# One encoder kernel, two rows of its schedule moved: GpSimd's rotary step one tile earlier, VectorE's row maxima ahead of the weights

## The chip, the cores and the metric

The kernel runs on one core of a Trainium2 chip. The metric is the device time of one execution in microseconds (us). The core has five engines that run their own instruction streams and wait for one another by semaphores: TensorE (PE, matmuls), VectorE (DVE), ScalarE (ACT), GpSimd (POOL) and SyncE (SP, which here only issues transfers). All measured times below are of this one core.

## The reference

Two layers of a bidirectional encoder on a sequence of 512 and a width of 1024, in float32. In each layer one normed input `h` goes through one wide projection; its columns feed three token mixers, their gate paths and the merge gates:

```python
h = rms_norm(x, norm_g)
proj = jnp.einsum('bsd,dc->bsc', h, w_in)
(a_q, a_k, a_v, a_g, a_lf, a_lb,
 b_q, b_k, b_v, b_g,
 c_q, c_k, c_v, c_g, merge) = jnp.split(proj, split_points(), axis=-1)
...
qb = apply_rope(b_q ...); kb = apply_rope(b_k ...)     # mixer B, 4 heads of 2 x 64
s = jnp.einsum('bhtqd,bhtkd->bhtqk', qblk, k) * scale
p = jax.nn.softmax(s, axis=-1)
w = p[:, :, 0] - lam * p[:, :, 1]
o = jnp.einsum('bhqk,bhke->bhqe', w, v)
...
qc = apply_rope(c_q ...); kc = apply_rope(c_k ...)     # mixer C, 8 heads of 64, dilated windows
...
y = jnp.stack([y_a, y_b, y_c], axis=2)
z = jnp.einsum('bsgw,gwd->bsgd', y, w_branch)
mixed = jnp.sum(jax.nn.sigmoid(merge) * z, axis=2)
x = x + jnp.einsum('bsd,de->bse', mixed, w_out)
```

Mixer A is a chunked gated linear attention in both directions. After the two layers a final `rms_norm` follows.

## The kernel before, in words

**Tiling.** The sequence of 512 lies along the free dimension. A layer runs four groups (`i`, one head of A, one head pair of B, two heads of C each), and then the branch and the output projections. Every matmul with weights is done in three products, since a float32 weight tile is split into a high part `wh` and a low part `wl`, and `h` into `hh` and `hl`: `product` (L930) issues high by high, high by low and low by high for each of the eight k-steps of a tile, so a tile is 24 matmuls of 128x512.

**The split of the weights.** SyncE loads a weight tile of 512 KB into one of three slots of `raw_w`. GpSimd's `split` rounds it to `wh` (L380, one instruction over 128x1024) and subtracts to `wl` (L385, two over 128x512). TensorE's `arrived` waits for the count of splits, so TensorE takes the tiles in the order in which GpSimd splits them, and a tile that comes late holds everything behind it on TensorE. The 17 tiles of a group come in the order three value tiles, `a`, `bq`, `bk`, `cq`, `ck`, `ag`, `bg`, `cg`, `m0` to `m5` (the merge gates).

**TensorE's order in a group.** It projects up to `bg` in full. The attention of B and C follows in twelve units `u`: 0 to 3 are the four query blocks of B, each with the scores of its two softmaxes (`scores(p)`, L1036 and L1037, four matmuls into the banks `score0` and `score1`), 4 to 11 those of C. Between their steps `fill(n)` runs n k-steps of the remaining projections (`cg`, then `m0` to `m5`), to cover the time in which the other engines work on the softmax. `turn_weights(u)` (L1044) transposes the weights `w` of unit u; it waits until VectorE has written them. The first part of the order is `scores(0)`, `fill(4)`, `scores(1)`, `fill(5)`, A's output in `obank` (L1063, L1066), `turn_weights(0)`, and then for u from 1 to 3 `scores(u + 1)`, `fill(5)`, for u = 1 the mean of squares (L1075), `turn_weights(u)`. The first `fill(5)` holds the last four k-steps of `cg` and the first of `m0`.

**VectorE's part.** `row_max(j)` takes the negative row maximum of score j, straight from PSUM for B (L794), with the mask added for C (L800). `weights(u)` scales the exponentials of unit u to `w`: for B a reciprocal (L829), a small multiply (L831), a full-width multiply (L832) and a full-width multiply-add (L834), for C a reciprocal and one multiply (L839, L841). ScalarE's `exp(j)` waits for `row_max(j)` and, from j = 4, for the weights that free its buffer. L851 reads A's output out of `obank`, once ScalarE has squared it (L622). `silu` (L777) finishes a gate.

**GpSimd's rotary step.** C's queries and keys are rotated on GpSimd: it waits for `swapped`, the eight transfers that exchange the halves of each head (four for B, and then four for C, which ScalarE issues in `swap_halves("ck")`), and runs three instructions over 128x1024 (L407, L408, L411). ScalarE's `high_parts(1)` (L540) then makes the high parts of C, and GpSimd the low parts (`low_parts`, L318, two instructions) ahead of the split of `m2`.

**What sets the order.** Nothing is scheduled by a program: each engine's stream stands in the code as written out, and the engines meet only at the semaphores. An engine that waits holds all that stands behind it.

Of the kernel before, what the change touches and what calls it, by code (L numbers as in the profile page):

```python
# [40 lines left out]
UNIT_TILES = TILES[4:]  # L41
# [78 lines left out]
def freed_by(u):  # L120

    return 4 if u < 3 else T[UNIT_TILES[u - 3]] + 1
# [22 lines left out]
def build(nc, x_d, w_d, par_d, up_d, fin_d, cos_d, sin_d, lmask_d, cmask_d, gmask_d, ident_d, out_d, gate_d, xkeep_d):  # L145
    with ExitStack() as ctx:
# [174 lines left out]
        def apart(eng):  # L321


            eng.sem_inc(s_passed.sem, 1)
# [44 lines left out]
        def _(pool):  # L369
# [18 lines left out]
            with pool.Fori(0, DEPTH) as L:  # L388
# [10 lines left out]
                def tiles(i):  # L399
                    G = L * NG + i  # L400
                    grp = Chain(pool, pool_grp, G)
                    for u in range(3, GU):
                        if u == 3 + UNIT_TILES.index("m1"):

                            pool.wait_ge(*swapped.at(G, 2 * 64))
                            apart(pool)
                            grp.did(pool.tensor_tensor(raw[:, :, :], raw[:, :, :], cos[:, :].unsqueeze(1).to_broadcast([P, 2, S]), ALU.mult))  # L407
                            grp.did(pool.tensor_tensor(rot[:, :, :], rot[:, :, :], sin[:, :].unsqueeze(1).to_broadcast([P, 2, S]), ALU.mult))  # L408
                            grp.last()
                            apart(pool)  # L410
                            pool.tensor_tensor(raw[:, :, :], raw[:, :, :], rot[:, :, :], ALU.add).then_inc(c_rotated.sem, 1)  # L411
                        if u == 3 + UNIT_TILES.index("m2"):


                            pool.wait_ge(*qk_high.at(G, 4))
                            pool.wait_ge(*split_done.at(L, i * GU + (u + 1)))
                            apart(pool)
                            grp.did(low_parts(pool, raw, 1, 0))
                            grp.last()
                            apart(pool)  # L420
                            low_parts(pool, raw, 1, 1).then_inc(c_parts.sem, 1)
                            pool.wait_ge(*c_parts.at(G, 1))
                        before = [t for t in range(u) if SLOT[t] == SLOT[u]]

                        split(L, i, 1 + u, SLOT[u], i * NT + (1 + (freed_by(before[-1]) if before else 0)))
# [245 lines left out]
        def _(dve):  # L671
# [22 lines left out]
            with dve.Fori(0, DEPTH) as L:  # L694
# [33 lines left out]
                with dve.Fori(0, NG) as i:  # L728
# [45 lines left out]
                    def silu(k, name):  # L774

                        dve.wait_ge(*tanh_done.at(G, k + 1))
                        free(dve.scalar_tensor_tensor(sg[:, k, :], sg[:, k, :], 1.0, proj[T[name] % 2][:, :], ALU.add, ALU.mult))  # L777
# [13 lines left out]
                    def row_max(j):  # L791
                        dve.wait_ge(*score_done.at(G, j + 1))
                        if j < 8:
                            dve.tensor_reduce(negmax[:, j:j + 1], score[j % 2][:, :], AX_X, ALU.max, negate=True).then_inc(max_ready.sem, 1)  # L794
                        else:
                            b = (j - 8) // 2
                            if j >= 10:
                                dve.wait_ge(*exp_done.at(G, j - 1))
                            apart(dve)
                            dve.tensor_tensor_reduce(sneg[:, j % 2, :], score[j % 2][:, :], lmask[:, S - P - P * b:2 * S - P - P * b], -1.0, 3.0e38,  # L800
                                                     ALU.add, ALU.min, negmax[:, j:j + 1]).then_inc(max_ready.sem, 1)
# [39 lines left out]
                            dve.tensor_scalar(w[:, u % 2, :], probs[:, j % 4, :], rs[:, j:j + 1], None, ALU.mult).then_inc(w_ready.sem, 1)  # L841

                    dve.wait_ge(*b_parts.at(G, 1))
                    row_max(2)
                    row_max(3)
                    weights(0)
                    for u in range(1, 4):
                        weights(u)
                        if u == 1:
                            dve.wait_ge(*sq_done.at(G, 1))  # L850
                            dve.scalar_tensor_tensor(y[:, i, :], obank[:, :], sc[:, 3:4], sg[:, 0, :], ALU.mult, ALU.mult).then_inc(y_read.sem, 1)  # L851
                        row_max(2 * u + 2)
                        row_max(2 * u + 3)
                        if u == 1:
                            silu(2, "cg")
                    weights(4)
                    row_max(10)
                    dve.wait_ge(*sq_done.at(G, 2))
                    dve.scalar_tensor_tensor(y[:, NG + i, :], obank[:, :], sc[:, 4:5], sg[:, 1, :], ALU.mult, ALU.mult).then_inc(y_read.sem, 1)
                    for u in range(5, 12):  # L860
                        weights(u)
                        if u < 10:
                            row_max(u + 6)
                        if u == 8:
                            dve.wait_ge(*r_done.at(G, 1))
                            dve.wait_ge(*y_read.at(G, 2))
                            grp.did(dve.tensor_tensor(y[:, i, :], y[:, i, :], rr[:, 0, :], ALU.mult))
                            dve.tensor_tensor(y[:, NG + i, :], y[:, NG + i, :], rr[:, 1, :], ALU.mult).then_inc(ab_normed.sem, 1)
# [376 lines left out]
```

## Time and profile before

| what | value |
|---|---|
| median of 3 runs | 1273.82 us (1273.72 to 1275.54) |
| the profiled execution | 1273.72 us, of which the traced span is 1271.5 us |
| PE busy | 1226.7 us, 96% of the span |
| POOL busy | 841.9 us, 66% |
| DVE busy | 652.6 us, 51% |
| ACT busy | 421.4 us, 33% |
| mean granted TensorE clock | 0.989 of full speed |

The busy share of TensorE is a modelled one, since matmuls overlap: a matmul of 128x512 is shown with some 390 ns, while the starts of two in a row are some 227 ns apart. For how fast TensorE gets through its stream the distances of the starts count, which the chain of waits gives. A layer's four groups start some 122 us apart. "G0" to "G7" below are the eight groups in order of time (G0 to G3 in the first layer, G4 to G7 in the second); G1 runs from 159.8 to 281.8 us.

### The profile page before, as it was taken

Reading aid. Unit: us, or ns where it says so; the run is one execution under the profiler, and the core shown is the slowest. Engines: PE = TensorE matmul, PEld = TensorE weight load, DVE = VectorE, ACT = ScalarE, POOL = GpSimd, SP = SyncE. Lnnn points to the kernel's source line nnn. Section 1 sums busy time; section 2 is a strip of 40 time slices with the busy share of each in tenths; the row PEclk is TensorE's granted clock in tenths of the full one; section 3 lists DMA queues with packets and bytes.
Section 4 is the critical chain, followed back from the end, with each engine's and each line's share of the span. In section 5 each row is a group of like instructions: output and inputs, shape, how many; then the busy total and the mean of one; then the engine's idle time right before and its main releaser. Section 6 shows DMA issues by size and latency. Waiting matters only on the chain.

```text
span 1271.5 us, 18600 instructions
## 1 busy us (share of the span) xinstructions
PE 1226.7 (96%) x5836; PEld 985.1 (77%) x5836; DVE 652.6 (51%) x991; ACT 421.4 (33%) x753; POOL 841.9 (66%) x602
## 2 busy tenths in 40 slices
PE   3999999999999999999979999999999999999996
PEld 1888788778877887788858878887888788877884
DVE  6257334632652374677343843384248315738743
ACT  3414532443245235300142354245324531450002
POOL 6488548745873676678847763876297638866880
PEclk8999999999999999999989999999999999999998
DMA  7152315331432233374233332333243325235621
GB/s 292 42 161 88 119 49 148 102 114 53 128 118 99 98 107 118 117 258 162 88 136 100 108 102 91 115 99 105 79 140 94 106 74 165 82 116 192 228 77 67
DMA packets 51927, 150.59 MB, mean 118 GB/s; under 512 B 6576, under 2 KB 8112, under 8 KB 51376
## 3 DMA queue, kind: packets, MB, share of 16 engines
q1 hardware_dynamic: 29376, 106.72, 24.8%
q10 hardware_dynamic: 22512, 43.40, 11.2%
q8 instruction: 18, 0.29, 0.1%
q14 instruction: 21, 0.17, 0.0%
HBM read 114.45 MB, written 18.87 MB: 105 GB/s over the span
## 4 chain that ended last, share of the span: by engine, by line
PE 94%; DVE 3%; issue 2%; ACT 0%; DMA 0%; POOL 0%; DVEq 0%; ACTq 0%; POOLq 0%
PE proj L930 55%; PE proj L988 11%; PE turn L1111 4%; PE turn L1044 3%; PE score L1111 3%; PE score L1036 2%; PE score L1037 2%; PE mbank L1052 2%; PE obank L1052 2%; PE mbank L1111 2%; PE obank L1111 2%; DVE six L692 1%; PE obank L1066 1%; PE score L1004 1%; PE obank L1063 1%
## 5 line engine op out<-in xcount | busy, mean ns | idle before, releaser
L385 POOL TENSOR_TENSOR wl<-raw_w,wh 128x512 fp32r<-128x512 f32 x356 | 505.1, 1439 | 33.2 <-POOL wh L380 33.2
L380 POOL TENSOR_SCALAR wh<-raw_w 128x1024 fp32r<-128x1024 f32 x178 | 219.1, 1231 | 302.1 <-PE proj L988 136.7
L930 PE MATMUL proj<-hh,wh 128*128 128x512 f32 x1024 | 405.8, 396 | 0.4 <-DVE big L904 0.4
L930 PE MATMUL proj<-hh,wl 128*128 128x512 f32 x1024 | 400.3, 391 | 0.0
L930 PE MATMUL proj<-hl,wh 128*128 128x512 f32 x1024 | 399.4, 390 | 0.0
L930 PEld LDWEIGHTS proj<-hh,wl 128*128 128x128 f32 x1024 | 192.2, 188 | 41.7
L930 PEld LDWEIGHTS proj<-hh,wh 128*128 128x128 f32 x1024 | 192.3, 188 | 40.8 <-issue 1.2
L930 PEld LDWEIGHTS proj<-hl,wh 128*128 128x128 f32 x1024 | 192.5, 188 | 38.7
L988 PE MATMUL proj<-wh,hh 128*128 128x384 f32 x256 | 87.2, 341 | 0.1
L760 DVE TENSOR_TENSOR group<-big,group 128x512 f32<-128x512 f32 x24 | 36.8, 1585 | 97.5 <-ACT big L531 97.5
L988 PE MATMUL proj<-wh,hl 128*128 128x384 f32 x256 | 85.6, 334 | 0.0
L988 PE MATMUL proj<-wl,hh 128*128 128x384 f32 x256 | 85.6, 334 | 0.0
L609 ACT ACTIVATE big<-turn 128x512 f32<-128x512 f32 x96 | 56.3, 595 | 84.7 <-PE turn L1044 84.7
L462 ACT ACTIVATE six<-big 128x512 f32<-128x512 f32 x24 | 14.4, 626 | 208.6 <-DVE big L904 208.5
L800 DVE CUSTOM_DVE_ANT_0 six<-score,lmask 128x512 f32<-128x512 f32 x64 | 43.3, 685 | 78.1 <-PE score L1037 78.0
L601 ACT ACTIVATE six<-score,negmax 128x512 f32<-128x512 f32 x64 | 43.5, 684 | 62.7 <-DVE negmax L794 62.7
L1036 PE MATMUL score<-yh 128*128 128x512 f32 x128 | 59.6, 466 | 0.0
L318 POOL TENSOR_TENSOR yh<-big,yh 64x1024 fp32r<-64x1024 f32 x16 | 38.1, 2379 | 30.3 <-ACT yh L540 28.9
L1044 PEld LDWEIGHTS turn<-ident,w 128*128 128x128 f32 x384 | 46.8, 141 | 13.8 <-issue 4.3
L988 PEld LDWEIGHTS proj<-wh,hh 128*128 128x128 f32 x256 | 48.0, 188 | 11.7 <-ACT group L505 6.1
L1044 PE MATMUL turn<-ident,w 128*128 128x128 f32 x384 | 56.4, 273 | 0.0
L601 ACT ACTIVATE six<-six,negmax 128x512 f32<-128x512 f32 x64 | 45.9, 718 | 28.5 <-DVE negmax L800 23.1
(162 smaller groups left out, 1758.3 us busy)
## 6 DMA issues: line engine op xcount, KB each, us to landing
raw_w<-weights SPq DMA_DIRECT2D x178, 512.0 KB, 3.3
gate_scratch<-gstage ACTq DMA_DIRECT2D x48, 256.0 KB, 2.0
six<-gate_scratch ACTq DMA_DIRECT2D x16, 768.0 KB, 5.1
big<-big ACTq DMA_DIRECT2D x64, 128.0 KB, 3.6
yh<-yh ACTq DMA_DIRECT2D x64, 128.0 KB, 2.4
x_scratch<-big SPq DMA_DIRECT2D x2, 2048.0 KB, 8.6
big<-x_scratch SPq DMA_DIRECT2D x2, 2048.0 KB, 9.9
big<-x_t SPq DMA_DIRECT2D x4, 512.0 KB, 5.8
```

Of the source, the lines that this page charges most:

```text
L318: return eng.tensor_tensor(yh[other, q_of(n, head):low_of(n, head) + 1:4, :], t[own, 0:2, :], yh[own, q_of(n, head):high_of(n, head) + 1:2 ...
L380: pool.tensor_scalar(wh[:, slot, :, :], src, 1.0, 1.0, ALU.mult, ALU.mult).then_inc(pool_high.sem, 1)
L385: ins = pool.tensor_tensor(wl[:, slot, half, :], src[:, half, :], wh[:, slot, half, :].bitcast(F32), ALU.subtract)
L601: act.activation(probs[:, j % 4, :], src, ACT.Exp, bias=negmax[:, j:j + 1], scale=k, accum_out=sums[:, j:j + 1]).then_inc(exp_done.sem, 1)
L609: act.activation((wt if u < 4 or u % 2 == 0 else wt1)[:, :, q:q + P], turn[u % 2][:, :].rearrange("p (k q) -> p k q", k=QB), ACT.Copy).the ...
L800: dve.tensor_tensor_reduce(sneg[:, j % 2, :], score[j % 2][:, :], lmask[:, S - P - P * b:2 * S - P - P * b], -1.0, 3.0e38, ALU.add, ALU.mi ...
L930: last = pe.matmul(dst, a[:, slot, k, :], b[:, k, :], start=(k == 0 and a is wh and b is hh), stop=(k == KT - 1 and a is wl))
L988: last = pe.matmul(proj[b % 2][:, 0:3 * P], a[:, k, P * b:P * b + P], c[:, 0:3, k, :], start=(k == 0 and n == 0), stop=(k == KT - 1 and n ...
L1036: pe.matmul(score[head][:, :], yh[:, q_of(n, head), q], yh[:, high_of(n, head), :], start=True, stop=False)
L1044: last = pe.transpose(turn[u % 2][:, P * k:P * k + P], w[:, u % 2, P * k:P * k + P], ident[:, :])
L1052: last = pe.matmul(dst, v[:, k, cols], weights[:, k, :], start=(k == 0), stop=(k == QB - 1))
L1111: last = pe.matmul(zbanks[zt % 6][:, :], a[:, SLOT[c % BRANCH_SLOTS], n, :], (yl if is_low else yh)[:, b, :], start=(k == 0 and a is wh an ...
```

## The change

Two orders are changed. On GpSimd the three rotary instructions of C, with their wait for the swapped halves, are issued ahead of the split of `m0` instead of ahead of the split of `m1`. On VectorE, in each unit of the attention, the row maxima of the next scores come ahead of the weights of this unit instead of behind them; the read of A's output (`y[:, i, :]`) comes behind `weights(0)` instead of behind `weights(1)`. No instruction is added or removed.

```diff
@@ tiles(i), GpSimd
                     for u in range(3, GU):
-                        if u == 3 + UNIT_TILES.index("m1"):
+                        if u == 3 + UNIT_TILES.index("m0"):
                             pool.wait_ge(*swapped.at(G, 2 * 64))
...
@@ VectorE
                     dve.wait_ge(*b_parts.at(G, 1))
-                    row_max(2)
-                    row_max(3)
-                    weights(0)
-                    for u in range(1, 4):
+                    for u in range(4):
+                        row_max(2 * u + 2)
+                        row_max(2 * u + 3)
                         weights(u)
-                        if u == 1:
+                        if u == 0:
                             dve.wait_ge(*sq_done.at(G, 1))
                             dve.scalar_tensor_tensor(y[:, i, :], obank[:, :], sc[:, 3:4], sg[:, 0, :], ...).then_inc(y_read.sem, 1)
-                        row_max(2 * u + 2)
-                        row_max(2 * u + 3)
                         if u == 1:
                             silu(2, "cg")
+                    row_max(10)
                     weights(4)
-                    row_max(10)
...
                     for u in range(5, 12):
-                        weights(u)
                         if u < 10:
                             row_max(u + 6)
+                        weights(u)
```

On VectorE, in the first units of a group, there stood behind the end of `weights(0)` (L834) the whole of `weights(1)` (L829 to L834), then the read of `obank` and the row maxima 4 and 5 (L794):

```order
L834 SCALAR_TENSOR_TENSOR w<-six,rs,w 128x512
L829 RECIPROCAL rs<-sums 128x2
L93 REGISTER_ALU
L831 TENSOR_SCALAR rs<-rs,sc 128x1
L832 TENSOR_SCALAR w<-six,rs 128x512
L93 REGISTER_ALU
L834 SCALAR_TENSOR_TENSOR w<-six,rs,w 128x512
L850 ISA
L851 ISA
L851 SCALAR_TENSOR_TENSOR y<-obank,sc,group 128x512
L792 REGISTER_ALU
L794 TENSOR_REDUCE negmax<-score 128x1
```

From the same place on, in the changed kernel (where the read of `obank` is line 850):

```order
L834 SCALAR_TENSOR_TENSOR w<-six,rs,w 128x512
L849 ISA
L850 ISA
L850 SCALAR_TENSOR_TENSOR y<-obank,sc,group 128x512
L792 REGISTER_ALU
L794 TENSOR_REDUCE negmax<-score 128x1
L792 REGISTER_ALU
L794 TENSOR_REDUCE negmax<-score 128x1
L829 RECIPROCAL rs<-sums 128x2
L93 REGISTER_ALU
L831 TENSOR_SCALAR rs<-rs,sc 128x1
L832 TENSOR_SCALAR w<-six,rs 128x512
```

The read of `obank` and two row maxima now stand between the weights of units 0 and 1.

On GpSimd, around the tile `m0`, its split (L380, L385) stood ahead of the wait (L405) and the rotary instructions, and the split of `m1` behind them:

```order
L380 TENSOR_SCALAR wh<-raw_w 128x1024
L381 ISA
L385 TENSOR_TENSOR wl<-raw_w,wh 128x512 x2
L405 ISA
L407 TENSOR_TENSOR big<-big,cos 128x1024
L408 TENSOR_TENSOR big<-big,sin 128x1024
L93 ISA
L411 TENSOR_TENSOR big<-big 128x1024
L378 ISA
L380 TENSOR_SCALAR wh<-raw_w 128x1024
```

In the changed kernel:

```order
L405 ISA
L407 TENSOR_TENSOR big<-big,cos 128x1024
L408 TENSOR_TENSOR big<-big,sin 128x1024
L93 ISA
L411 TENSOR_TENSOR big<-big 128x1024
L377 ISA
L378 ISA
L380 TENSOR_SCALAR wh<-raw_w 128x1024
L381 ISA
L385 TENSOR_TENSOR wl<-raw_w,wh 128x512 x2
```

The split of `m0` now stands behind the wait and the three rotary instructions, directly ahead of the split of `m1`.

## Rows read from the trace of the kernel before

**Rows 1.** The profile's page: busy time of each engine; engines in the chain that ended last.

```profile
PE 1226.7 (96%) x5836; PEld 985.1 (77%) x5836; DVE 652.6 (51%) x991; ACT 421.4 (33%) x753; POOL 841.9 (66%) x602
...
PE 94%; DVE 3%; issue 2%; ACT 0%; DMA 0%; POOL 0%; DVEq 0%; ACTq 0%; POOLq 0%
```

**Rows 2.** The chain that ended last, in order of time: start us, us, what; G0, G7.

```profile
101.78 3.45 PE proj L930 x15
...
1087.25 3.45 PE proj L930 x15
```

**Rows 3.** The same chain in G1.

```profile
223.71 3.45 PE proj L930 x15
...
229.78 0.45 PE turn L1044 x4
...
235.45 0.44 PE turn L1044 x4
...
236.81 3.44 PE proj L930 x15
...
272.02 0.44 PE turn L1044 x4
```

**Rows 4.** Waits of POOL, whole span: us in total, times, longest us.

```profile
POOL big L407 <- DMA big<-big: 18.9, 8, 3.4
```

**Rows 5.** Timeline of POOL in G1: start us, us, instruction xcount [idle before].

```profile
215.90 2.89 POOL L407 TENSOR_TENSOR big<-big,cos 128x1024 f32<-128x1024 f32 x1 [2.30 <-DMA big<-big]
...
221.34 2.40 POOL L411 TENSOR_TENSOR big<-big 128x1024 f32<-128x1024 f32 x1 [0.18 <-POOL big L408]
223.71 1.05 POOL L380 TENSOR_SCALAR wh<-raw_w 128x1024 fp32r<-128x1024 f32 x1
224.94 2.54 POOL L385 TENSOR_TENSOR wl<-raw_w,wh 128x512 fp32r<-128x512 f32 x2 [0.18 <-POOL wh L380]
231.10 2.39 POOL L318 TENSOR_TENSOR yh<-big,yh 64x1024 fp32r<-64x1024 f32 x1 [3.62 <-ACT yh L540]
233.67 2.36 POOL L318 TENSOR_TENSOR yh<-big,yh 64x1024 fp32r<-64x1024 f32 x1 [0.18 <-POOL yh L318]
```

**Rows 6.** Timeline of POOL, the rotary step's last instruction in G0.

```profile
100.40 2.41 POOL L411 TENSOR_TENSOR big<-big 128x1024 f32<-128x1024 f32 x1 [0.18 <-POOL big L408]
```

**Rows 7.** The same in G7.

```profile
1084.59 2.40 POOL L411 TENSOR_TENSOR big<-big 128x1024 f32<-128x1024 f32 x1 [0.18 <-POOL big L408]
```

**Rows 8.** Timeline of DVE in G1, units 0 to 3, and the weights of unit 9.

```profile
226.61 1.29 DVE L794 TENSOR_REDUCE negmax<-score 128x1 f32<-128x512 f32 x2
...
228.26 0.48 DVE L832 TENSOR_SCALAR w<-six,rs 128x512 f32<-128x512 f32 x1
228.77 0.75 DVE L834 SCALAR_TENSOR_TENSOR w<-six,rs,w 128x512 f32<-128x512 f32 x1
...
231.59 0.75 DVE L851 SCALAR_TENSOR_TENSOR y<-obank,sc,group 128x512 f32 x1 [0.56 <-ACT group L622]
232.25 1.28 DVE L794 TENSOR_REDUCE negmax<-score 128x1 f32<-128x512 f32 x2
...
234.85 1.47 DVE L832 TENSOR_SCALAR w<-six,rs 128x512 f32<-128x512 f32 x1
236.35 0.75 DVE L834 SCALAR_TENSOR_TENSOR w<-six,rs,w 128x512 f32<-128x512 f32 x1
...
239.62 1.39 DVE L832 TENSOR_SCALAR w<-six,rs 128x512 f32<-128x512 f32 x1
241.05 1.42 DVE L834 SCALAR_TENSOR_TENSOR w<-six,rs,w 128x512 f32<-128x512 f32 x1
...
269.14 0.15 DVE L839 RECIPROCAL rs<-sums 128x1 f32<-128x1 f32 x1
```

**Rows 9.** Timeline of PE at the end of the first layer.

```profile
639.60 1.12 PE L922 MATMUL mbank<-six,mean 128*128 128x512 f32 x2 [1.84 <-DVE six L686]
```

**Rows 10.** Busy time in stretches: length, PE, PEld, DVE, ACT, POOL, granted clock, DMA.

```profile
640.00:645.00 5.00, 1.58 (x4) 0.38 (x2) 1.13 (x6) 3.34 (x5) 1.88 (x2) 1.00 0.99 348
```

## The prediction

> **What bounds the kernel now.** I read the page first. TensorE is busy for 96% of the span, and in the chain that ended last it holds 94% [rows 1]: what ends the kernel is TensorE's stream, and another engine counts only where TensorE waits for it. So I took the chain in order of time. In G1, between the first `fill(5)` and the transposes of unit 1, piece follows piece without a hole: 15 matmuls of 128x512 take 3.45 us, a distance of 0.230 us, and the transposes of a unit take 0.44 to 0.45 us [rows 3]. Inside a group no engine keeps TensorE waiting. The change adds and removes no instruction, so it can gain only what TensorE waits for there, which is nearly nothing, and it can lose wherever something comes later than TensorE asks for it. The work is to set, for each thing the two moves delay, its new end against the time at which TensorE wants it.
>
> **The rotary step ahead of m0's split (GpSimd).** In all eight groups GpSimd reaches the rotary step before the swapped halves are there: 18.9 us of waiting for that transfer in eight times, up to 3.4 us [rows 4]. In G1 it waits 2.30 us, starts at 215.90 and is through at 223.71, where the split of m1 begins at once [rows 5]. A start that is set by a transfer doesn't come earlier by moving the step up the queue. So the rotary step stays where it is, and the split of m0, which was done ahead of this wait, now comes behind it. A split costs 1.05 us, a gap of 0.18 us and 2.54 us, 3.77 in all [rows 5], and m0 would be ready at 227.48. TensorE wants m0 as the last three matmuls of the `fill(5)` that starts at 223.71, behind twelve of `cg`: at 223.71 + 12 x 0.230 = 226.47 [rows 3]. That is 1.01 us late. In G0 the rotary step ends at 102.81 [rows 6], the split would at 106.58, and m0 is wanted at 101.78 + 2.76 = 104.54 [rows 2]: 2.04 us late. In G7 it ends at 1086.99 [rows 7], the split at 1090.76, against 1087.25 + 2.76 = 1090.01 [rows 2]: 0.75 us. These are the first two and the last of eight; the other five lie between 0.75 and 1.1 us. With 0.9 us for each of the seven the first term alone is 2.0 + 7 x 0.9 = 8.3 us.
>
> One thing could soften it: the load of m3, which SyncE issues when m0 is split, no longer runs beside the swap. How much sooner the swap then lands no row shows. It is bounded by nothing on one side and by the whole wait of 2.30 us on the other [rows 5]; I take 0.2 us, since that load starts when most of the swap is under way, and leave it in the rounding. What the move could bring is an earlier rotated C, and nobody can use it: GpSimd's own next step on it starts at 231.10, held by ScalarE's high parts and not by the rotation that was over at 223.71 [rows 5].
>
> **The second effect of that move: m1's split lies beside weights(0).** Before, GpSimd was idle from 227.48 to 231.10 [rows 5], and in that hole VectorE made the weights of unit 0, with L832 in 0.48 and L834 in 0.75 us. Beside a working GpSimd the same L832 took 1.47 and 1.39 us and L834 up to 1.42 [rows 8]. Now m1's split fills 227.48 to 231.25. weights(0) starts its L832 at 228.26 and would end between 229.5 and 228.26 + 1.47 + 1.42 = 231.15; the transposes of unit 0 want it at 229.78 [rows 3]. That is 0 to 1.4 us late, but this isn't added to m0's 1.0 us: TensorE has already slipped by that much. Both together I put at 1.05 us a group, since either of them alone gives about this.
>
> **Row maxima ahead of the weights (VectorE).** This is the larger risk. Before, weights(1) was done ahead of the read of `obank` at 231.59, 3.9 us before its transposes at 235.45 [rows 3, 8]. Now it stands behind the read of `obank`, which waits for ScalarE's square and starts at 231.59 however early VectorE gets there, and behind row maxima 4 and 5, which end at 232.25 + 1.28 = 233.53 [rows 8]. From the end of a pair of maxima to L832 it is 228.26 - 227.90 = 0.36 us. So L832 starts at 233.9. Alone, L832 and L834 take 1.23 us and end at 235.1, in time. But there GpSimd runs the low parts of C: two instructions of 2.39 and 2.36 us from 231.10 to 236.03 [rows 5], and, with m1's split in front, up to 1 us later. If each of VectorE's two is held behind one of those, L834 ends only at some 237.0 + 0.75 = 237.8. TensorE wants it at 235.45 + 1.05 = 236.5. So the added lateness lies between nothing (it has 1.4 us to spare) and 1.3 us. I take 0.8: the nearest rows are L832 in 1.47 us beside this very L318 and 1.39 beside a split, never 0.48 while GpSimd works.
>
> What the trace shows of this (L832 at 1.47 instead of 0.48 beside L318, the maxima of L794 at 1.28 and 1.29 with and without GpSimd at work [rows 8]) bears on a rule of the Trainium skill, SBUF — State Buffer, section Who interferes with whom: the pair of ports that VectorE and GpSimd share is locked for a whole instruction, a tensor_scalar in its fast mode or an operation with two SBUF inputs is blocked by it, a tensor_reduce is not. By that rule the change puts what can't be blocked first and what can be blocked beside L318, and weights(1) would be late by its full 1.3 us instead of 0.8, 4 us more over the kernel. The row of 241.05, L834 at 1.42, agrees with it; the row of 236.35, L834 at 0.75, shows that it happens only when GpSimd is working.
>
> Units 2 and 3 repeat this with less. From the end of the scores to the wanted transposes TensorE gives 3.44 us (a `fill(5)`) [rows 3]. VectorE needs the second maximum (0.64) with a step before it, 0.36, and then 1.23 us alone or 1.39 + 1.42 = 2.81 beside GpSimd [rows 8]: 2.3 to 3.9 us. So each is between 1.1 us early and 0.5 us late. In G1 of before both were made beside GpSimd in part (2.25 and 2.85 us). I take 0.2 us each, 0.4 a group. Their maxima come sooner for unit 3, and TensorE doesn't wait for those.
>
> Units 4 to 11 have cover. The tightest is unit 9, whose weights start at 269.14, behind the long normalisation of y, and are wanted at 272.02 [rows 3, 8]. A row maximum of C in front of them is one instruction of some 0.7 us (half of a pair's 1.28), and a slow multiply 1.5: together 2.35 us with the reciprocal, against 2.88. Cost nothing; if that cover went it would be some 0.5 us a group.
>
> Short waits don't cost clock: TensorE sat idle for 1.84 us at 637.8 and the stretch that follows was granted 1.00, the full 2.4 GHz level [rows 9, 10]; all waits above are about that long or shorter.
>
> **Sum.** A group: 1.05 + 0.8 + 0.4 = 2.25 us. G0 has the late m0 of 2.04 us, which takes up most of its late weights: 0.5 us more than the others. 8 x 2.25 + 0.5 = 18.5 us. The profiled execution took 1273.72 us, 0.1 under the median of the runs shown, so 1273.7 + 18.5 = 1292 us.
>
> **The rivals.**
> - Only m0 is late. VectorE finds gaps in GpSimd's work, as at 236.35 [rows 8], and TensorE's slip at m0 covers weights(1) to (3). Against it: L318 is nearly 5 us long with a gap of 0.18 us. 8.3 us: 1282 us.
> - Everything collides: both weights instructions are held in every unit. 1.4 + 1.3 + 2 x 0.5 = 3.7 us a group, 29 us: 1303 us. For it: unit 3 shows both slow [rows 8].
> - The swap lands early enough that m0 is in time, and only the weights are late. Late weights(1) against an unmoved 235.45: 236.03 + 0.75 = 236.8, 1.35 us, and 0.2 for the rest, 12 us: 1286 us.
> - Not slower. The place is the swap's end. If without m3's load beside it it lands 1.0 us sooner (2.0 in G0), m0 is in time, L318 is not pushed back, and if VectorE then gets in ahead of the second L318 weights(1) ends by 235.45. The price is then nothing, 1274 us. A gain would have to come out of the pace of the matmuls, where the two pieces of 15 differ by 0.01 us [rows 3]; over the 168 of a group's fillers that is 0.1 us, 1 us in all: 1273. It needs two lucky landings in every group, and the decisive point is 1.0 us of 2.30.
>
> **How the numbers follow.** The forecast gets 0.57, only m0 0.15, everything collides 0.12, only the weights 0.09, not slower 0.07, of which 0.03 is a gain. A measurement of this kernel tells 0.2% (2.5 us) from no change. Slower is 0.57 + 0.15 + 0.12 + 0.09 = 0.93, within 0.2% 0.04, faster 0.03. The forecast's own spread, from the ends of its terms at half weight, is 1286 to 1298. For 8 in 10 the range reaches down over the case of m0 alone, to 1280, and up to 1301, which leaves out the far half of the colliding case and the unchanged one.
>
> **What would show it.** In the profile after: waits of TensorE that end by POOL's L385 (m0) at the first `fill(5)`, near 1 us, 2 in G0; L407 still starting right behind the transfer at the same distance from the group's start; the weights' L832 and L834 in units 0 and 1 longer than 0.48 and 0.75 us, and waits of L1044 for them, the longest in unit 1. A group's distance goes from 122 to 124.2 us. It would be wrong if L407 started over 1 us earlier in the group, or if L834 of unit 1 ended before its transposes are due, or if TensorE's clock fell inside a group.

## The result, and the profile after

The changed kernel takes 1296.67 us (median of 4 runs, 1296.06 to 1297.77), the kernel before 1273.99 us in the same comparison: 1.0174 times, 95% interval 1.016 to 1.0187. That is 22.7 us slower; 18.5 were forecast. The profiled execution took 1297.32 us with a span of 1295.3.

The page of the changed kernel, its parts on busy time and on the chain that ended last:

```profile
PE 1232.5 (95%) x5836; PEld 983.1 (76%) x5836; DVE 649.4 (50%) x991; ACT 421.5 (33%) x753; POOL 826.0 (64%) x602
...
PE 69%; DVE 11%; issue 8%; DMA 4%; POOL 3%; ACTq 2%; ACT 2%; DVEq 0%; POOLq 0%
```

TensorE's busy time hardly moved against [rows 1], and its share of the chain fell from 94% to 69%: the chain now leaves TensorE in every group. Where it leaves is in the waits of TensorE, which inside a group had none before (us in total, times, longest):

```profile
PE turn L1041 <- DVE w L834: 9.2, 17, 0.9
PE proj L927 <- POOL wl L385: 8.1, 8, 1.2
```

Both are new. The first is the transposes waiting for the weights of B (17 times: for units 1 and 2 in every group, and for unit 0 in G7), the second the first matmul on m0 waiting for its split, once in each of the eight groups.

The timeline of POOL in G1, which starts at 162.80 (the columns are those of [rows 5]):

```profile
218.89 2.41 POOL L407 TENSOR_TENSOR big<-big,cos 128x1024 f32<-128x1024 f32 x1 [7.69 <-DMA big<-big]
...
224.28 2.41 POOL L411 TENSOR_TENSOR big<-big 128x1024 f32<-128x1024 f32 x1 [0.18 <-POOL big L408]
226.65 1.06 POOL L380 TENSOR_SCALAR wh<-raw_w 128x1024 fp32r<-128x1024 f32 x1
227.89 2.53 POOL L385 TENSOR_TENSOR wl<-raw_w,wh 128x512 fp32r<-128x512 f32 x2 [0.18 <-POOL wh L380]
...
231.62 3.04 POOL L385 TENSOR_TENSOR wl<-raw_w,wh 128x512 fp32r<-128x512 f32 x2 [0.18 <-POOL wh L380]
234.84 2.40 POOL L318 TENSOR_TENSOR yh<-big,yh 64x1024 fp32r<-64x1024 f32 x1 [0.18 <-POOL wl L385]
237.41 2.44 POOL L318 TENSOR_TENSOR yh<-big,yh 64x1024 fp32r<-64x1024 f32 x1 [0.18 <-POOL yh L318]
```

The rotary step starts 56.1 us into the group, as it did at 215.90 of a group that began at 159.75 [rows 5]: at 56.15. GpSimd got there early and now waits 7.69 us instead of 2.30 for the same transfer. The rest of the stream is one block: the splits of m0 and m1 and the two low-part instructions, from 226.65 to 239.85 with gaps of 0.18 us at most, where before it was idle from 227.48 to 231.10.

The timeline of DVE in G1:

```profile
231.88 1.64 DVE L834 SCALAR_TENSOR_TENSOR w<-six,rs,w 128x512 f32<-128x512 f32 x1
234.95 0.75 DVE L850 SCALAR_TENSOR_TENSOR y<-obank,sc,group 128x512 f32 x1 [1.43 <-ACT group L622]
235.62 1.28 DVE L794 TENSOR_REDUCE negmax<-score 128x1 f32<-128x512 f32 x2
...
237.13 0.48 DVE L832 TENSOR_SCALAR w<-six,rs 128x512 f32<-128x512 f32 x1
237.65 2.75 DVE L834 SCALAR_TENSOR_TENSOR w<-six,rs,w 128x512 f32<-128x512 f32 x1
...
243.14 1.20 DVE L832 TENSOR_SCALAR w<-six,rs 128x512 f32<-128x512 f32 x1
244.38 1.41 DVE L834 SCALAR_TENSOR_TENSOR w<-six,rs,w 128x512 f32<-128x512 f32 x1
...
249.22 0.75 DVE L834 SCALAR_TENSOR_TENSOR w<-six,rs,w 128x512 f32<-128x512 f32 x1
```

L834, which takes 0.75 us where GpSimd is idle, took 1.64 in unit 0 (231.88, beside m1's split), 2.75 in unit 1 (237.65, until the second L318 was over) and 1.41 in unit 2. The read of `obank` and the maxima kept their 0.75 and 1.28 us. The last row is unit 3, made while GpSimd waited, in 0.75 again.

The timeline of PE in G1, first the start of m0 and then that of the transposes of unit 1:

```profile
230.58 0.49 PE L927 MATMUL proj<-hh,wh 128*128 128x512 f32 x1 [1.02 <-POOL wl L385]
```

```profile
240.45 0.66 PE L1041 MATMUL turn<-ident,w 128*128 128x128 f32 x4 [0.64 <-DVE w L834]
```

To see the slip and not only the wait, I set the starts of TensorE's matmuls against the start of their group. This table is worked out from the timelines of PE: G2 of each kernel, us from the group's first matmul; the last column is the distance to the next group. "A's output" is the first matmul into `obank`, right behind m0's first k-step.

| kernel | A's output | transposes 0 | transposes 1 | transposes 2 | transposes 3 | next group |
|---|---|---|---|---|---|---|
| before | 67.23 | 69.86 | 75.55 | 80.34 | 85.13 | 121.95 |
| after | 68.68 | 71.30 | 77.76 | 83.15 | 87.99 | 124.80 |
| rotary step alone | 68.45 | 71.07 | 76.73 | 82.21 | 87.29 | 124.11 |
| maxima alone | 67.25 | 69.87 | 77.41 | 82.77 | 87.62 | 124.44 |
| maxima alone, GpSimd kept away | 67.22 | 69.85 | 75.53 | 80.39 | 85.22 | 122.04 |
| both, m0 wanted later | 66.89 | 70.72 | 77.54 | 82.94 | 87.78 | 124.59 |
| both, GpSimd kept away | 68.41 | 71.03 | 76.69 | 81.48 | 86.31 | 123.15 |
| rotary step alone, GpSimd kept away | 68.49 | 71.11 | 76.79 | 81.59 | 86.38 | 123.20 |
| before with few low parts | 67.30 | 69.93 | 75.59 | 80.39 | 85.43 | 122.25 |
| maxima ahead from unit 2 on | 67.24 | 69.87 | 75.53 | 81.28 | 86.13 | 122.91 |

Row "after" minus row "before": 1.45 us at m0, 0.77 more at unit 1 (2.21), 0.60 more at unit 2 (2.81), next to nothing from unit 3 on (2.86, 2.85). The eight groups make up nearly all of the 23.8 us between the two spans.

G7 is the exception. It lost 3.7 us, because there the transposes of unit 0 waited too. The timelines of DVE and POOL, 68.5 us into G7:

```profile
1111.79 1.57 DVE L832 TENSOR_SCALAR w<-six,rs 128x512 f32<-128x512 f32 x1
```

```profile
1111.80 2.68 POOL L385 TENSOR_TENSOR wl<-raw_w,wh 128x512 fp32r<-128x512 f32 x2 [0.18 <-POOL wh L380]
```

In the other groups m1's first L385 started 0.13 to 0.51 us behind this L832, which then took 0.48 to 0.60 us. In G7 the rotary step had started 0.16 to 0.55 us sooner in the group than in the others, since its transfer had landed sooner, and L385 started 0.02 us behind L832. So the group with the earliest transfer became the slowest.

### The profile page after: what moved, and what is told of

It is laid out like the page before. It is cut to its first block, busy times and chain, and to the rows that moved or that the text cites. A ratio compares the mean times of both kernels' runs of the same rounds, so it can differ in the third digit from the quotient of the medians.

```text
span 1295.3 us, 18600 instructions
## 1 busy us (share of the span) xinstructions
PE 1232.5 (95%) x5836; PEld 983.1 (76%) x5836; DVE 649.4 (50%) x991; ACT 421.5 (33%) x753; POOL 826.0 (64%) x602
## 4 chain that ended last, share of the span: by engine, by line
PE 69%; DVE 11%; issue 8%; DMA 4%; POOL 3%; ACTq 2%; ACT 2%; DVEq 0%; POOLq 0%
PE proj L927 35%; PE proj L985 11%; DMA big<-big 4%; PE turn L1108 3%; PE turn L1041 3%; PE score L1108 3%; DVE w L834 3%; PE mbank L1049 2%; PE obank L1049 2%; ACTq L569 2%; PE mbank L1108 2%; PE obank L1108 2%; POOL big L408 1%; PE score L1034 1%; PE score L1033 1%
## 5 line engine op out<-in xcount | busy, mean ns | idle before, releaser
L385 POOL TENSOR_TENSOR wl<-raw_w,wh 128x512 fp32r<-128x512 f32 x356 | 497.2, 1417 | 33.3 <-POOL wh L380 33.3
L380 POOL TENSOR_SCALAR wh<-raw_w 128x1024 fp32r<-128x1024 f32 x178 | 210.4, 1182 | 326.5 <-PE proj L927 143.0
L601 ACT ACTIVATE six<-score,negmax 128x512 f32<-128x512 f32 x64 | 43.5, 685 | 55.4 <-DVE negmax L794 55.2
L407 POOL TENSOR_TENSOR big<-big,cos 128x1024 f32<-128x1024 f32 x8 | 20.1, 2507 | 61.7 <-DMA big<-big 61.7
L765 DVE TENSOR_TENSOR big<-big,cos 128x1024 f32<-128x1024 f32 x8 | 14.8, 1846 | 79.1 <-DMA big<-big 79.1
```

Of the source, the lines that this page charges most:

```text
L380: pool.tensor_scalar(wh[:, slot, :, :], src, 1.0, 1.0, ALU.mult, ALU.mult).then_inc(pool_high.sem, 1)
L385: ins = pool.tensor_tensor(wl[:, slot, half, :], src[:, half, :], wh[:, slot, half, :].bitcast(F32), ALU.subtract)
L601: act.activation(probs[:, j % 4, :], src, ACT.Exp, bias=negmax[:, j:j + 1], scale=k, accum_out=sums[:, j:j + 1]).then_inc(exp_done.sem, 1)
```

## The experiments

Each kernel is compared with the kernel before, timed beside it on the same chip. "Slip" is how much later a start lies in its group than in the kernel before.

### The two moves apart, and the late units apart

Rotary step alone:

```diff
-                        if u == 3 + UNIT_TILES.index("m1"):
+                        if u == 3 + UNIT_TILES.index("m0"):
```

> Only the rotary step is moved ahead of the split of m0; VectorE's order is that of before. Theory (two delays that share one slip): TensorE waits only for m0, some 1.1 us a group with a slow start after it, 1.3 us in all, as in the changed kernel's G1; weights(0) beside m1's split is covered by that slip, and weights(1), still ahead of the read of obank, is in time. 8 x 1.3 = 10.5 us: 1284 to 1285 us. Rival (the rotary move is what makes the weights late, by pushing m1's split and the low parts into VectorE's way): waits of the transposes for L834 appear here as well, and the time is near the changed kernel's, 1290 us or more.

Measured: 1294.57 us (1292.29 to 1297.25), ratio 1.0158 (1.0138 to 1.0178), 20 us slower. Waits of TensorE:

```profile
PE proj L930 <- POOL wl L385: 7.1, 8, 1.0
PE score L1036 <- ACT six L601: 5.9, 8, 1.8
...
PE turn L1044 <- DVE w L834: 1.5, 2, 0.7
```

The theory as I put it falls: the wait for m0 is there as expected, 1.0 to 1.5 us of slip in seven groups (1.7 in G0, 0.3 of it from ahead of m0), but the time is twice it. The transposes hardly wait (twice, for unit 0 in G1 and G7), so the rival as worded doesn't hold either, though its cause does. The wait sits at a place neither named: `scores(3)` waits for ScalarE's exponentials. The timeline of DVE in G1 shows why:

```profile
234.03 2.30 DVE L832 TENSOR_SCALAR w<-six,rs 128x512 f32<-128x512 f32 x1
236.36 2.80 DVE L834 SCALAR_TENSOR_TENSOR w<-six,rs,w 128x512 f32<-128x512 f32 x1
239.08 0.74 DVE L851 SCALAR_TENSOR_TENSOR y<-obank,sc,group 128x512 f32 x1
239.74 1.27 DVE L794 TENSOR_REDUCE negmax<-score 128x1 f32<-128x512 f32 x2
```

And ScalarE's first exponential of unit 2, in the timeline of ACT:

```profile
240.45 0.69 ACT L601 ACTIVATE six<-score,negmax 128x512 f32<-128x512 f32 x1 [3.96 <-DVE negmax L794]
```

In G1 weights(1) sat beside both low-part instructions: L832 2.30 us, L834 2.80 (in the groups other than G1 and G7 L832 met the end of m1's split, 1.18 us, and L834 the first of the two, 2.80). It was still in time for its own transposes, but in VectorE's old order the read of `obank` and the maxima 4 and 5 stand behind it. Those maxima came at 239.74, their exponentials ended at 241.8, and `scores(3)` needs the banks that these read. In six groups this cost 0.9 to 1.0 us on top of m0 up to the transposes of unit 3; they lost 2.1 to 2.6 us in all. G1 and G7 lost 4.0: 1.0 at m0, 0.9 at the transposes of unit 0, where m1's split had held L832 for 1.5 us, and 2.0 at `scores(3)`.

Maxima alone (VectorE's part of the change; GpSimd as before):

> Only VectorE's row maxima are ahead of the weights (with the read of obank behind weights(0)); GpSimd's order is that of before, and m0 is in time. Theory: weights(1) starts its L832 at 233.9 in G1's times, is held by the second L318 until 236.03 and ends near 236.9, 1.4 us late; with the slow start behind it 1.6, and unit 2 adds some 0.5: 2.1 us a group, 17 us, 1291 us. With the rotary step alone at 10.5 the parts then sum to more than the 22.7 us of both, since the slip at m0 covers part of weights(1). Rival (the weights are late only because the rotary move pushed the splits): no wait of L1041 over 0.3 us, 1279 us or less.

Measured: 1298.43 us (1296.36 to 1299.79), ratio 1.0189 (1.0172 to 1.0206), 24 us slower. Waits of TensorE:

```profile
PE turn L1041 <- DVE w L834: 18.0, 15, 2.5
```

The mechanism is the expected one, in place and in cause; the rival falls, since m0 is in time and m1's split doesn't move. The size is missed by 7 us: the group takes 2.5 us more, not 2.1, G3 and G7 lose 4.8 and 4.4. The timelines of DVE and POOL in G1:

```profile
234.07 0.75 DVE L850 SCALAR_TENSOR_TENSOR y<-obank,sc,group 128x512 f32 x1 [2.06 <-ACT group L622]
234.74 1.28 DVE L794 TENSOR_REDUCE negmax<-score 128x1 f32<-128x512 f32 x2
...
236.26 2.55 DVE L832 TENSOR_SCALAR w<-six,rs 128x512 f32<-128x512 f32 x1
238.84 0.75 DVE L834 SCALAR_TENSOR_TENSOR w<-six,rs,w 128x512 f32<-128x512 f32 x1
```

```profile
236.16 2.35 POOL L318 TENSOR_TENSOR yh<-big,yh 64x1024 fp32r<-64x1024 f32 x1 [0.18 <-POOL yh L318]
```

L832 waited for the second L318 to end (238.51) and took 2.55 us, and L834 came only behind it, 0.75 us: 239.6, that is 77.4 us into the group, where the transposes were wanted at 75.5. I had put the end of L832 at the end of that L318; it came 0.3 us behind it, and with it L834. In G3 and G7 L834 was held as well, by the first instruction of m2's split (1.61 us), so that unit 1 was 2.7 us late and not 1.9, and TensorE had waited for 2.54 us there.

Then, in these two groups, TensorE's clock fell. Busy time in a stretch of G3 (length, PE, PEld, DVE, ACT, POOL, clock, DMA share, GB/s):

```profile
488.90:492.30 3.40, 2.96 (x9) 2.57 (x10) 1.78 (x4) 0.82 (x2) 3.36 (x3) 0.50 0.17 39
```

The granted clock was 0.50, the 1.2 GHz level, for 3.4 us; in G7 it was the same at 1123.7. Half the clock over 3.4 us is worth up to 1.7 us. In G3 and G7 the slip grew by 2.1 and 1.7 us behind unit 1, in the other groups by 0.6. By an estimate from these figures 2.6 us of the 24, and 3.4 at most, are clock and not VectorE's order. Another 1.0 us went between the layers, where the granted clock was 0.50 for 10.2 us against 6.8 in the kernel before; no run takes that apart.

The parts alone cost 20 and 24 us (some 21 by the estimate without the clock), both together 22.7. They don't add up at all, which no step of the forecast said so strongly.

Row maxima ahead of the weights in units 4 to 11 alone:

```diff
-                    weights(4)
                     row_max(10)
+                    weights(4)
...
                     for u in range(5, 12):
-                        weights(u)
                         if u < 10:
                             row_max(u + 6)
+                        weights(u)
```

> Row maxima ahead of the weights in units 4 to 11 alone; units 0 to 3 and GpSimd as before. Theory: all of it lies under cover (unit 9, the tightest, has some 0.5 us left): the same time as before within 0.2%, 1273 to 1276 us, and no wait of TensorE for L841. Rival: units 6 to 9 lose their cover beside the splits of m4 and m5: a wait of 0.3 to 0.6 us in one unit of each group, 2.5 to 5 us, 1277 to 1279 us.

Measured: 1274.26 us (10 runs, 1273.77 to 1275.97), ratio 1.0001 (0.9992 to 1.0011). No wait of TensorE for L841, and the distances of G1 to G6 are those of before to 0.06 us. The cover of the late units is enough; all of the loss is in units 0 to 3.

### GpSimd kept away from the weights

The maxima alone, with GpSimd kept away from weights(1):

```diff
-                            grp.did(low_parts(pool, raw, 1, 0))
+                            grp.did(few_low_parts(pool, raw, 1, 0))
...
-                            low_parts(pool, raw, 1, 1).then_inc(c_parts.sem, 1)
+                            few_low_parts(pool, raw, 1, 1).then_inc(c_parts.sem, 1)
                             pool.wait_ge(*c_parts.at(G, 1))
+                            pool.wait_ge(*w_ready.at(G, 2))
```

> As the maxima alone, but GpSimd is kept away from weights(1): its two low-part instructions of C cover 16 columns instead of 512 (the rest of the low parts is left out of the computation; their buffer is zeroed once at the start), and it begins the split of m2 only when weights(1) is done. Theory (the hold by GpSimd makes weights(1) late, not its place in the order): L832 and L834 of unit 1 take 0.48 and 0.75 us, the transposes of unit 1 don't wait, and what is left is unit 2 beside m2's split, 0.3 to 0.7 us a group: 1276 to 1280 us. Rival (the order alone makes it late: the read of obank and two maxima in front): unit 1 waits as in the maxima alone, 1289 us or more.

`few_low_parts` takes 16 columns of each low part instead of 512, so this kernel leaves out the rest of C's low parts.

Measured: 1278.41 us (1276.28 to 1279.09), ratio 1.0029 (1.0018 to 1.004). The timeline of DVE in G1, L840 and L842 being the old L832 and L834:

```profile
234.66 0.48 DVE L840 TENSOR_SCALAR w<-six,rs 128x512 f32<-128x512 f32 x1
235.18 0.75 DVE L842 SCALAR_TENSOR_TENSOR w<-six,rs,w 128x512 f32<-128x512 f32 x1
...
239.31 1.66 DVE L842 SCALAR_TENSOR_TENSOR w<-six,rs,w 128x512 f32<-128x512 f32 x1
```

Unit 1 took 0.48 and 0.75 us, in the same order of instructions, and its transposes started at 75.53 us of the group, exactly as before. VectorE's order was untouched and GpSimd's work beside it was gone, so the place in the order alone isn't what costs; it costs because it is beside GpSimd. Unit 2 (239.31, L842 at 1.66 beside m2's split) was late by 0.05 us in most groups, less than the 0.3 to 0.7 expected, and by 0.9 in G3 and G7. What is left of the difference in the profiled execution is 0.7 us at G0's first scores, 0.1 to 0.3 us each in G4 to G6, and 1.2 us between the layers, where the granted clock was 0.50 for 10.2 us as in the maxima alone.

Both moves, with the same two edits on GpSimd:

> The changed kernel, with the low parts of C cut to 16 of 512 columns (the rest is left out of the computation, the buffer zeroed once) and the split of m2 begun only behind weights(1). Theory: the slip at m0 of 1.35 to 1.45 us stays and covers weights(0) beside m1's split; weights(1) takes 1.23 us and is no longer late; unit 2 adds 0 to 0.3. 8 x 1.5 = 12 us and the 1 to 4 us that the maxima alone with a free port had over the kernel before: 1287 to 1290 us. Rival (with everything shifted, the order of VectorE is late of itself): 1295 us.

Measured: 1287.05 us (1284.39 to 1287.61), ratio 1.0092 (1.0075 to 1.0109). Waits of TensorE:

```profile
PE proj L935 <- POOL wl L392: 7.4, 8, 1.0
...
PE turn L1049 <- DVE w L842: 1.3, 2, 0.7
```

As expected, and m0's slip stays, with 1.0 to 1.4 us for the 1.35 to 1.45 expected. In G0 and G4 the slip is 2.3 and 2.8 us, but 1.0 and 1.5 of it were there ahead of m0 (in G4 the granted clock was 0.50 for 3.4 us at the group's start). But for G5, where m1's split held L832 of unit 0 for 1.57 us, the transposes of units 1 to 3 follow at the old distances: of the 22.7 us, some 10 were held weights.

The rotary step alone, with few low parts, and the split of m1 begun only behind weights(1) (besides what the diffs above show):

```diff
+                        if u == 3 + UNIT_TILES.index("m1"):
+                            pool.wait_ge(*w_ready.at(G, 2))
                         if u == 3 + UNIT_TILES.index("m2"):
```

> The rotary step alone ahead of m0's split, VectorE's order as before, the low parts of C cut to 16 columns, and the split of m1 begun only behind weights(1). Theory (new, after the rotary step alone took 20 us and not 10.5): what it costs beyond the wait for m0 is that m1's split and the low parts hold weights(0) and (1), behind which the read of obank and the row maxima 4 and 5 stand, for whose exponentials scores(3) waits. With GpSimd kept away these are in time, only m0's 1.2 to 1.45 us a group are left: 1284 to 1287 us, and no wait of L1036 for ScalarE's L601. Rival (the rest comes from ScalarE or from the swap's transfers): the same 1292 to 1295 us.

Measured: 1285.31 us (1284.15 to 1286.0), ratio 1.0082 (1.0065 to 1.0099). The one new wait of TensorE that is over 1 us in total:

```profile
PE proj L939 <- POOL wl L392: 7.9, 8, 1.2
```

No wait for L601 is left. So the rotary step costs 10 to 11 us by m0 alone (the slip is 1.1 to 1.6 us in all groups but the first, 2.0, of which 0.8 was there ahead of m0), and the 9 us that it cost beyond that came from the held weights. This is what the missed expectation of the first experiment had open.

The control for these three, the kernel before with few low parts:

> Control: the kernel before with the low parts of C cut to 16 columns (left out otherwise) and the buffer zeroed once at the start. All theories: TensorE has no wait inside a group to lose or gain, so the time is that of before, 1273 to 1276 us, but for what the zeroing costs at the start (under 1 us).

Measured: 1278.38 us (1277.83 to 1280.78), ratio 1.0036 (1.0021 to 1.005). All theories missed this: leaving work out made the kernel 4.2 us slower. The wait is

```profile
PE score L1043 <- DMA yh<-yh: 1.6, 6, 0.5
```

`scores(4)` waits for the copies of C's parts. Beside it the busy time of the same stretch of G1, 76.2 to 81.2 us into the group (length, PE, PEld, DVE, ACT, POOL, clock, DMA share, GB/s), first of the control, then of the kernel before:

```profile
237.00:242.00 5.00, 4.82 (x24) 3.77 (x23) 3.91 (x8) 2.22 (x6) 4.02 (x4) 1.00 0.53 157
```

```profile
236.00:241.00 5.00, 5.00 (x26) 4.12 (x25) 3.94 (x7) 2.25 (x6) 4.38 (x5) 1.00 0.22 52
```

The transfers moved 157 instead of 52 GB/s there. With short low parts GpSimd splits m2 4 us sooner, so SyncE loads the next tile of 512 KB sooner, beside the copies. That the one delays the other is read from these rows; no run took the load alone away. In the three kernels above the wait in front of m1's or m2's split keeps that load later, and in the table their unit 3 follows unit 2 by 4.8 us as before, and only the control's by 5.0, so the control is no exact base for them; the table of starts is what their verdicts rest on. In these four kernels 0.6 to 0.9 us is lost at the first scores of G0, where A's masked scores came later. G0 of the runs without this edit lies 0 to 0.4 us behind there. That wasn't followed up.

### One slip or a sum

Both moves, with one k-step of the fillers moved on TensorE:

```diff
                     scores(1)
-                    fill(5)
+                    fill(4)
...
                         scores(u + 1)
-                        fill(5)
+                        fill(6 if u == 1 else 5)
```

> The changed kernel with one filler k-step moved on TensorE: fill(4) behind scores(1) and fill(6) in unit 1, so that m0 is first wanted after the transposes of unit 0 and its wait goes. Theory (the delays share one slip; the latest of them, weights(1), sets it): the wait for POOL's L385 is gone, but the transposes of unit 1 still start at about 77.6 us of the group, because weights(1) does; the group stays near 124.7 us and the time at 1294 to 1297 us. Rival (the delays add up): each group loses its 1.35 us at m0, 11 us in all, 1286 us.

Measured: 1298.81 us (1295.65 to 1301.41), ratio 1.0191 (1.0168 to 1.0214). The wait for L385 is gone, and the one for the weights has grown from 9.2 us in 17 times to

```profile
PE turn L1041 <- DVE w L834: 14.3, 23, 2.0
```

In the table A's output is at 66.89, earlier than before the change, and the transposes of unit 1 are at 77.54 all the same. What was taken away at m0 came back at the transposes of unit 0, which waited 0.95 us for weights held beside m1's split (L834 at 1.64). Taking the delay of 1.45 us away bought 0.2 us a group. The time is 1.8 us above what was expected, since one group of the profiled execution (G4) lost 2.8 us more than the others: m1's split held L832 of unit 0 there, TensorE waited for 2.03 us, and the granted clock then was 0.50 for 3.4 us. So the delays don't add: unit 1 starts when its weights are there, however TensorE spent the time until then.

The maxima ahead of the weights from unit 2 on, unit 1 and all ahead of it as before (the diff is against the changed kernel; GpSimd's part is as before too):

```diff
-                    for u in range(4):
+                    row_max(2)
+                    row_max(3)
+                    weights(0)
+                    weights(1)
...
+                    row_max(4)
+                    row_max(5)
+                    silu(2, "cg")
+                    for u in range(2, 4):
                         row_max(2 * u + 2)
                         row_max(2 * u + 3)
                         weights(u)
```

> As the maxima alone, but weights(0), weights(1), the read of obank, the maxima 4 and 5 and the silu stand in the order of before; the maxima are ahead of the weights from unit 2 on. Theory: unit 1 is on time; weights(2) now starts behind the maxima 6 and 7, at 78.6 us of the group, beside m2's split, takes 2.0 to 2.7 us with its reciprocal, and ends at 80.8 to 81.3 against the transposes wanted at 80.33: 0.5 to 1.0 us late and 0.2 for the slow start, unit 3 adds at most 0.3. 0.7 to 1.3 us a group, 1280 to 1284 us. Rival (unit 1 carries all of the loss and units 2 and 3 are late only as its followers): no wait of L1041 over 0.2 us, 1276 us or less.

Measured: 1281.93 us (1281.4 to 1283.18), ratio 1.0059 (1.0042 to 1.0076).

```profile
PE turn L1045 <- DVE w L834: 6.1, 8, 0.8
```

The timeline of DVE in G1, units 2 and 3:

```profile
237.62 1.29 DVE L794 TENSOR_REDUCE negmax<-score 128x1 f32<-128x512 f32 x2 [2.29 <-PE score L1038]
...
239.15 1.34 DVE L832 TENSOR_SCALAR w<-six,rs 128x512 f32<-128x512 f32 x1
240.53 1.66 DVE L834 SCALAR_TENSOR_TENSOR w<-six,rs,w 128x512 f32<-128x512 f32 x1
...
245.11 1.01 DVE L832 TENSOR_SCALAR w<-six,rs 128x512 f32<-128x512 f32 x1
```

As expected: unit 2 beside m2's split takes 1.34 and 1.66 us and is 0.8 to 0.95 us late in every group. So of the 2.5 us that the maxima alone cost in most groups, 1.0 is unit 2 on its own and 1.5 is what putting unit 1 last adds. Another 1.0 us of the profiled execution went between the layers, where the granted clock was again 0.50 for 10.2 us.

## Why the prediction was right, point by point

- **What bounds the kernel.** Right. TensorE had no wait inside a group, and all of the loss is new waits there. The busy share of TensorE fell by one point while the time rose by 1.8%: it would not have shown it.
- **The rotary step doesn't start earlier.** Right in G1 to 0.06 us; in G0 it did start 0.9 us sooner, more than the 0.2 us taken.
- **m0 is late.** The mechanism was right, the size short: the slip was 1.33 us in G1 against 1.01 forecast for it, and 1.45 in G2. The profile shows 1.02 us of idle there, yet the next matmuls are 1.33 late. The shown end of a matmul lies 0.16 us behind the slot in which the next could start (0.39 us shown at a distance of 0.23), and the first matmul after a wait keeps 0.33 us to the next.
- **weights(0) beside m1's split is covered by m0's slip.** Right in seven groups of the changed kernel: L834 took 1.64 to 1.69 us and the transposes of unit 0 didn't wait. In G7 L832 was held as well and they did, 0.9 us more. And the 1.05 us a group can't be read as the price of the rotary step: alone it cost 20 us, because VectorE's old order puts the maxima behind the held weights. The prediction weighed that move only with the new order behind it.
- **weights(1) beside the low parts.** 0.8 us forecast, 0.79 and 0.77 measured in G1 and G2; L834 ended at 240.40 behind the second L318, as described. With GpSimd away it was in time. That the size fits is partly luck: 0.8 was picked between 0 and 1.3, and it takes off a slip of TensorE at m0 that was itself 0.3 short. And the reason given, that L832 is never 0.48 us while GpSimd works, did not hold: L832 took 0.48 to 0.51 us in seven groups and L834 2.75.
- **Units 2 and 3.** 0.4 us forecast, 0.6 measured, all of it in unit 2; unit 3 was free, since TensorE's slip had let GpSimd run dry by then.
- **Units 4 to 11 cost nothing.** Right, and shown alone.
- **Short waits don't cost clock.** Right for the changed kernel, whose longest wait inside a group was 1.2 us: the granted clock was 1.00 in all eight groups. But the row read for it stops short: behind the 640 to 645 us of [rows 10], in which TensorE was busy for 1.58 us, the granted clock was 0.50 from 645.4 to 652.2. And inside a group, waits of 2.54 us in the maxima alone and 2.03 us with m0 wanted later came with 3.4 us at 0.50 that began between 0.4 us before and 1.3 us behind the end of the wait.
- **G0 0.5 us above the others.** Wrong, without much weight: its m0 slipped by 1.44 us and not 2.04, since its swap landed 0.9 us sooner in the group, and it lost 2.9 us at the transposes of unit 3 like the others (2.65 to 2.9). The one that lost more was G7, 3.7 us, for the reason shown above.
- **The sum.** The terms mis-sized are m0 (0.3 to 0.4 us a group short) and unit 2 (0.2 short): some 0.55 x 8 = 4.4 us, against the 4.2 between 18.5 and 22.7. That m0's share is a term of its own doesn't hold, though. With no wait for m0 unit 1 was still 2.0 us late, so what fell short is the time at which weights(1) ended: 1.85 us of slip by the forecast's terms, 2.1 to 2.2 measured.
- **The rivals.** "Only m0" fell; "everything collides" (3.7 us a group, 29 us in all) overstated it, since the delays cover one another, and only G7 lost that much; "not slower" and "the swap lands early" fell: the swap landed at most 0.9 us sooner, and m0 was late in all eight groups.

Two readings of rows in the prediction don't hold. It takes L834 at 236.35 (0.75 us) as one without GpSimd at work. GpSimd began m2's split 0.12 us behind its start, and it was that instruction that took longer, 1.55 us instead of 1.05:

```profile
236.47 1.55 POOL L380 TENSOR_SCALAR wh<-raw_w 128x1024 fp32r<-128x1024 f32 x1 [0.44 <-POOL yh L318]
```

So what counts is which of the two is first. And the two rows of L794, 1.29 and 1.28 us, both lie beside GpSimd at work [rows 5, 8]. The comparison with an idle GpSimd is in the maxima alone with GpSimd kept away, where the same instruction, L802 there, took 1.28 us.

On the rule of the Trainium skill (SBUF — State Buffer, section Who interferes with whom) that an instruction blocked at the shared ports waits out the other's whole instruction: L834 at 2.75 us beside an L318 of 2.44, and at 0.75 once GpSimd was away, agree with it. What it would have given for unit 1, the full 1.3 us, was too much; L832 got in between the two L318 and took 0.48 us.

## What to carry to other kernels

When the engine that bounds a kernel has no waits, reordering another engine has nothing to gain there and can lose; work out for each instruction pushed back when it is wanted, and lengthen it by what the neighbour on the shared ports will be doing at that new time. Delays of one stream are not a sum: what comes last sets the slip, so test the parts together as well as apart, since here each half cost about as much as the whole. Look at every round of the loop, not at one: a start that moves by less than 0.1 us can decide which engine holds the other. And check the granted clock before putting a group's loss down to an order. Read slips as starts against the start of the loop round, not from the idle column, which understated them by 0.3 us a time.

## What was not expected of the hardware

- The two streams take turns at the gaps. GpSimd's next instruction comes 0.18 us behind its last, and by the rows whoever is first there goes first: L832 took 0.48 us where it came just ahead of the second L318 (G1 of the changed kernel), and 2.55 us where it came behind it (G1 of the maxima alone), with the total of the pair at 3.2 to 3.3 us in both.
- Less than 0.1 us decides which of them is held. L832 of unit 0 took 1.49 to 1.57 us where m1's first L385 started 0.02 us behind it or earlier (G7 of the changed kernel, G1 and G7 of the rotary step alone), and 0.48 us where it started 0.05 us behind it (G3 of the rotary step alone). In the maxima alone L834 of unit 1 took 1.61 us where m2's split started 0.03 us behind it (G3 and G7) and 0.75 where it started 0.12 us behind it (the other six). G3 and G7 are the last groups of a layer, which stand outside GpSimd's loop in the code (`tiles(NG - 1)`), and there the split follows the low parts 0.1 us sooner. The timed runs of these two kernels spread over 3 to 5 us, those of before over up to 3.
- A late instruction can cost clock on top: TensorE waited for 2.54 us in G3 and G7 of the maxima alone and for 2.03 in G4 with m0 wanted later, and in each the granted clock was 0.50 for 3.4 us around or just behind the end of the wait.
- Less work made a kernel slower: cutting two instructions of 2.4 us to 0.25 cost 4.2 us, with transfers that met where they hadn't met before (157 against 52 GB/s in the stretch).
